# Two-layer diffusion trunk on eight cores: the order of attention units within a head, and how far values follow scores

**Trace summary.** How to read it: one execution, slowest core, us unless ns; L and a number is a source line. 1 busy time by engine, 2 the same in 40 slices (tenths; PEclk the granted TensorE clock), 3 DMA queues, 4 the chain that set the end, 5 groups by cost and what they waited for, 6 DMA issues and landing times.

```text
span 2815.8 us, 47079 instructions; the slowest of 8 cores (2791.4 to 2815.8 us)
## 1 busy us (share of the span) xinstructions
PE 2327.9 (83%) x13072; PEld 1141.4 (41%) x13072; DVE 962.6 (34%) x1768; ACT 1333.5 (47%) x2547; POOL 603.3 (21%) x760
## 2 busy tenths in 40 slices
PE   0667748688888899999995777778888888999999
PEld 0222223244444347544442333445555443444444
DVE  2545423333334323232323776122222232323221
ACT  0555549789999411111112434777777771111110
POOL 5244311000010001101003663333233420110000
PEclk9988879899999999999997998899999889999999
DMA  8677679655447453531325331865445635423111
GB/s 142 137 142 136 110 117 137 116 123 110 103 120 183 144 173 100 132 107 38 99 74 144 94 94 42 101 74 89 87 90 81 110 88 172 146 60 90 53 53 53
DMA packets 292036, 299.98 MB, mean 107 GB/s; under 512 B 113424, under 2 KB 201616, under 8 KB 290832
## 3 DMA queue, kind: packets, MB, share of 16 engines
q1 hardware_dynamic: 146384, 220.63, 26.4%
q0 software_dynamic: 145408, 76.35, 22.3%
HBM read 316.20 MB, written 82.31 MB: 142 GB/s over the span
## 4 chain that ended last, share of the span: by engine, by line
PE 61%; issue 9%; ACT 9%; DVE 7%; DMA 6%; SPq 4%; POOL 3%; ACTq 0%; DVEq 0%; POOLq 0%
PE pb L1036 23%; PE pb L1056 11%; PE pb L945 6%; ACT arena L1172 6%; PE pb L910 4%; PE pb L906 4%; PE pb L832 4%; PE pb L938 4%; PE pb L962 2%; POOL arena L1661 2%; SPq L1766 1%; DMA arena<-qa_s 1%; DMA arena<-xT 1%; SPq L1756 1%; DMA xs<-arena 1%
## 5 line engine op out<-in xcount | busy, mean ns | idle before, releaser
L1172 ACT ACTIVATE arena<-pb 128x512 bf16<-128x512 f32 (+2 forms) x1568 | 803.0, 612 | 125.9 <-PE pb L910 64.5
L1036 PE MATMUL pb<-arena 128*128 128x512 bf16 (+1 forms) x3168 | 652.2, 369 | 2.5 <-DVE arena L754 2.3
L945 PE MATMUL pb<-arena 128*128 128x512 bf16 (+5 forms) x1136 | 377.2, 353 | 157.3 <-POOL arena L1661 89.4
L1036 PEld LDWEIGHTS pb<-arena 128*128 128x128 bf16 x3168 | 310.7, 98 | 341.8 <-issue 8.6
L1236 ACT ACTIVATE arena<-pb 128x512 bf16<-128x512 f32 (+1 forms) x198 | 113.5, 573 | 534.7 <-PE pb L1036 534.5
L704 POOL TENSOR_TENSOR arena<-arena 128x512 bf16<-128x512 f32 (+1 forms) x152 | 150.2, 993 | 929.4 <-PE pb L1036 577.1
L910 PE MATMUL pb<-arena 128*128 128x512 bf16 (+5 forms) x880 | 325.2, 382 | 11.6 <-DMA arena<-qb_s 9.3
L1056 PE MATMUL pb<-arena 128*128 128x512 bf16 (+1 forms) x1584 | 324.5, 367 | 5.9 <-DVE arena L1508 5.9
L832 PE MATMUL pb<-arena 128*128 128x512 bf16 (+1 forms) x936 | 245.7, 413 | 70.2 <-DVE arena L754 44.2
L1508 DVE TENSOR_TENSOR arena<-pb,arena 128x512 bf16<-128x512 f32 (+1 forms) x198 | 131.0, 662 | 493.0 <-PE pb L1036 472.1
L938 PE MATMUL pb<-arena 128*128 128x129 bf16 x2304 | 240.5, 230 | 17.0 <-ACT arena L1172 15.7
(11 more groups left out here) (124 smaller groups left out, 2134.1 us busy)
## 6 DMA issues: line engine op xcount, KB each, us to landing
arena<-xs SPq DMA_DIRECT2D x288, 256.0 KB, 3.2
arena<-l_ada_w POOLq DMA_DIRECT2D x48, 512.0 KB, 7.6
xs<-arena SPq DMA_DIRECT2D x96, 256.0 KB, 2.3
arena<-xT SPq DMA_DIRECT2D x88, 256.0 KB, 4.1
wg_s<-l_ffn_w_gate POOLq DMA_DIRECT2D x44, 256.0 KB, 6.8
wd_s<-l_ffn_w_down POOLq DMA_DIRECT2D x44, 256.0 KB, 6.6
arena<-wg_s SPq DMA_DIRECT2D x44, 256.0 KB, 4.6
arena<-wd_s SPq DMA_DIRECT2D x44, 256.0 KB, 10.1
```

What stands on the lines that cost most here:

```text
L945: ins = e.matmul(pb[bb][:, c0:c1], v, P[:, off:off + c1 - c0], start=(first and i == 0), stop=fin, skip_group_check=True)
L1036: ins = e.matmul(pb[b][:, 0:N], w[:, fs, c * 128:(c + 1) * 128], h[:, c, 0:N], start=(c == 0), stop=(c == 7))
L1172: e.activation(PT[l][g % 6][:, 0:width], pb[b][:, 0:width], AF.Exp, scale=SC[kind]).then_inc(FREE_A[b].h, FREE_A[b].up((l, 'u', g)))
```

**Old kernel.**

- time, median of 3: 2813.46 us (2808.73 to 2822.48)
- profiled execution, its own time: 2817.38 us
- its span, slowest of 8 cores: 2815.8 us
- TensorE matmul busy: 2327.9 us (83%)
- ScalarE busy: 1333.5 us (47%)
- VectorE busy: 962.6 us (34%)
- GpSimd busy: 603.3 us (21%)

**Reference program.**

```python
def even_mixer(h, hc, p, rows, cols, need_ctx):          # layer 0
    ...
    o_a = from_blocks(lax.map(lambda qb: dense_attend(qb, k_all, v_all, scale_a), to_blocks(q_a)))
    ...
    o_b = neighbourhood_attention(q_b, k_b, na_heads(vn), kc_b, vc_b, idx, bias)
    o = jnp.concatenate([o_a.reshape(b, s, -1), o_b.reshape(b, s, -1)], axis=-1) @ p['w_out']
    ...

def windowed_gqa_latent(q, k, v, k_ctx, v_ctx, sink):    # layer 1, C
    ...
    valid = ((s_pos[:, None, :] >= 0) & (s_pos[:, None, :] < s)
             & (jnp.abs(t[:, :, None] - s_pos[:, None, :]) <= GQA_WINDOW))
    ...
    p = jax.nn.softmax(jnp.concatenate([s_band, s_ctx, s_sink], axis=-1), axis=-1).astype(v.dtype)
    ...

def diff_attend(q, k, v, lam, scale):                    # layer 1, D
    s = jnp.einsum('bqhcd,bkhcd->bhcqk', q, k).astype(jnp.float32) * scale
    p = jax.nn.softmax(s, axis=-1)
    w = (p[:, :, 0] - lam * p[:, :, 1]).astype(v.dtype)
    return jnp.einsum('bhqk,bkhe->bqhe', w, v)
```

**Patch.** The plan of units is reordered. For each head, the two context units of the short stream come first, then the long stream's units with the masked ones of the short stream spread evenly between them. The first head keeps the old order, and the last head of the last chunk of layer 1 has its masked units at the end. The values of a masked unit come 4 steps behind its scores in layer 0 (other units 3) and 5 in layer 1 (others 2), and never ahead of the values of the unit before them in their stream; the step of a stream's last values (`done`) now sets its drain. The bias tables of B (EBAT) are made one head earlier, and their store to memory follows three steps after. The units, their sizes and all arithmetic stay as they were.

```diff
--- before.py
+++ after.py
@@ -261,13 +261,36 @@
                         hf = h % 2 if kind in ('B', 'D') else h // 4
                         self.qslot.append((hf, half[hf] % (2 if l == 0 else 4)))
                         half[hf] += 1
-                    us = stream_units(kind, ci)
-                    self.first[s] = len(self.units)
-                    for i, u in enumerate(us):
-                        self.units.append((s, i == 0, i == len(us) - 1, *u))
+                ua, ub = [[(s - 1 + k, i == 0, i == n - 1, *u) for i, u in enumerate(us)] for k, us, n in
+                          [(k, us, len(us)) for k, us in enumerate([stream_units(x, ci) for x in (('A', 'B') if l == 0 else ('D', 'C'))])]]
+                if (self.pos.get(ci), h) == (0, 0):
+                    self.units += ua + ub
+                elif l == 1 and (ci, h) == (ords[-1], 7):
+                    self.units += ub[:2] + ua + ub[2:]
+                else:
+
+                    self.units += ub[:2]
+                    rest = ub[2:]
+                    for i, u in enumerate(ua):
+                        self.units.append(u)
+                        k = (i + 1) * (len(rest) + 1) // (len(ua) + 1)
+                        while len(ub) - 2 - len(rest) < k:
+                            self.units.append(rest.pop(0))
+                    self.units += rest
         self.G = len(self.units)
         self.cstart.append(self.G)
         self.last = {u[0]: g for g, u in enumerate(self.units) if u[2]}
+        self.first = {u[0]: g for g, u in enumerate(self.units) if u[1]}
+
+        self.vat, self.vstep, before = {}, {}, {}
+        for g, u in enumerate(self.units):
+            kind = self.streams[u[0]][0]
+            st = max(g + ((LA + 1 if l == 0 else 5) if u[4] else LA), before.get(kind, 0) + (1 if u[1] else 0))
+            assert st < g + 6
+            before[kind] = st
+            self.vat.setdefault(st, []).append(g)
+            self.vstep[g] = st
+        self.done = {s: self.vstep[g] for s, g in self.last.items()}
 
         self.jobs, self.at = [], {}
 
@@ -291,7 +314,7 @@
         g = self.G + LA
         self.NFS = 2 + l
         self.fstep = {g: 0, g + 1: 1} if l == 0 else {g: 0, g + 1: 1, g + 4: 2}
-        g += 2 if l == 0 else 5
+        g += 2 if l == 0 else 6
         for m in range(8):
             for k in range(8):
                 todo.append((g, ('O', ords[-1], m), k, 8))
@@ -299,7 +322,7 @@
         if l == 1:
             for s, (kind, ci, h) in enumerate(self.streams):
                 if kind == 'D' and h % 2 == 1:
-                    todo.append((self.last[s] + LA + 9, ('T', ci, h // 2), 0, 1))
+                    todo.append((self.done[s] + 9, ('T', ci, h // 2), 0, 1))
 
         nk = ('F', l, 0)
         u0, u1 = self.cstart[nci - 1], self.cstart[nci]
@@ -340,10 +363,11 @@
 
         self.fin1, self.fin2, self.dss, self.dob = {}, {}, {}, {}
         for s, (kind, ci, h) in enumerate(self.streams):
-            g = self.last[s] + LA
+            g = self.done[s]
             self.fin1.setdefault(g, []).append(s)
             if kind != 'D' and h % 2 == 1:
-                self.fin2.setdefault(g + 2, []).append(s)
+                after = [self.done[x] for x in range(s + 1, len(self.streams)) if self.streams[x][0] == kind][:1]
+                self.fin2.setdefault(min([g + 2] + [max(x - 1, g) for x in after]), []).append(s)
             if kind == 'D' and h % 2 == 1:
                 self.dss.setdefault(g + 2, []).append(s)
                 self.dob.setdefault(g + 4, []).append(s)
@@ -354,8 +378,8 @@
         if l == 0:
             for s, (kind, ci, h) in enumerate(self.streams):
                 if kind == 'A' and self.pos[ci] == 0:
-                    self.EBAT[self.first[s] + 8] = h
-                    self.spq.setdefault(2 if h < 2 else self.first[s - 4] + 12, []).append(('lib', h))
+                    self.EBAT[self.first[s - 2 if h else s] + (14 if h else 8)] = h
+                    self.spq.setdefault(2 if h < 2 else self.first[s - 6 if h > 2 else 0] + (16 if h > 2 else 10), []).append(('lib', h))
         for s in range(len(self.streams)):
             self.spq.setdefault(self.first[s - 2] if s >= 2 else 0, []).append(('q', s))
         js = [j for j in self.jorder if j[0] == 'O']
@@ -1012,8 +1036,8 @@
                     up_and_gate(l, 0, A.fstep[g])
                 for ev in A.at.get(g, []):
                     job(*ev)
-                if 0 <= g - LA < G:
-                    values(g - LA)
+                for v in A.vat.get(g, []):
+                    values(v)
 
         def up_and_gate(l, ci, f):
             N = CH[ci][1]
@@ -1409,6 +1433,7 @@
                     kind, ci, h = A.streams[s]
                     if g in A.EBAT:
 
+                        hh, h = h, A.EBAT[g]
                         if h == 0:
                             e.wait_ge(NAM.h, NAM['m'])
                         if h >= 2:
@@ -1417,6 +1442,7 @@
                         e.wait_ge(EBX.h, EBX[h])
                         TT(EB[h % 2][:, 0:896], ebf[:, :], namt[:, 0:896], ALU.mult).then_inc(EBM.h, EBM.up((h, 0)))
                         TT(EB[h % 2][:, 896:1472], ebf[:, 192:768], namt[:, 896:1472], ALU.mult).then_inc(EBM.h, EBM.up((h, 1)))
+                        h = hh
                     if tabs and kind == 'B':
                         b = g % NS
                         if ci == 0:
@@ -1822,7 +1848,7 @@
                 if kind == 'B' and A.pos[ci] >= 1 and ci < 4:
 
                     p = [x for x in range(s) if A.streams[x][0] == 'B' and A.streams[x][1] < 4 and A.streams[x][2] % 2 == h % 2][-1]
-                    gl = [x for x in range(A.first[p], A.last[p] + 1) if A.units[x][4]][-1]
+                    gl = [x for x in range(A.first[p], A.last[p] + 1) if A.units[x][0] == p and A.units[x][4]][-1]
                     e.wait_ge(PM.h, PM[l, gl])
                     if A.pos[A.streams[p][1]] == 0:
                         e.wait_ge(EBS[h % 2].h, EBS[h % 2][6 + h % 2])
@@ -1838,12 +1864,10 @@
                 e.dma_start(out=libt[h % 2], in_=lib_d[:, h * 896:(h + 1) * 896]).then_inc(LIB[h % 2].h, LIB[h % 2].up(h))
 
             for g in range(A.END):
-                if l == 0 and g < A.G:
-                    s, first = A.units[g][:2]
-                    kind, ci, h = A.streams[s]
-                    if first and kind == 'B' and ci == 0:
-                        e.wait_ge(EBM.h, EBM[h, 1])
-                        e.dma_start(out=eb_d[h], in_=EB[h % 2]).then_inc(EBS[h % 2].h, EBS[h % 2].up(h))
+                if g - 3 in A.EBAT:
+                    h = A.EBAT[g - 3]
+                    e.wait_ge(EBM.h, EBM[h, 1])
+                    e.dma_start(out=eb_d[h], in_=EB[h % 2]).then_inc(EBS[h % 2].h, EBS[h % 2].up(h))
                 for ev in A.spq.get(g, []):
                     if ev[0] == 'q':
                         load_q(ev[1])
```

**After the run.** Run time went up by 1.2%.

The changed kernel takes 2850.08 us (2848.4 to 2853.68, 4 runs) against 2814.99 us before (2808.73 to 2822.48, 4 runs): a ratio of 1.0125, 95% interval 1.0098 to 1.0152. It is 35 us slower; 2785 us was forecast, in a range of 2737 to 2815. (One of the experiments, the new order with the old lag, had a disturbed die in all but one of its six runs; it is given by that one run and by the cores of the other die, the slowest of which took 2902 to 2920 us in all six.)

A forecast was written before the change was run, and what follows sets the result against it. ScalarE was taken to bound layer 0's attention, GpSimd's masking to cause TensorE's idle time in layer 1's. Gains of 20 us (layer 1) and 8 us (layer 0) gave 2813 - 20 - 8 = 2785 us, range 2737 to 2815.

The forecast's parts named there:

- What bounds before, and what goes: Layer 1's attention: GpSimd's masking makes TensorE idle, about 87 us of the stage; spreading masked units removes nearly all.
- Layer 0: Layer 0's attention, bound by ScalarE: drains fall two steps ahead of the next use, ScalarE's idle shrinks by 8 us.
- the spread as it was read: Masked units counted over the whole stream: two long units behind the last in layer 0, three in layer 1.
- the clock in layer 1 only: Layer 1's attention: granted clock stays near 0.9, since one long gap per head remains.
- Layer 1: Layer 1's attention: 87 us of waits removed, 67 us returned through drain waits, net gain 20 us.
- the collision as forecast: Layer 1: both streams' last values in one step, VectorE drains long first; 2.7 us per head, 85 us in all.
- the allowance that ScalarE's other work would hide part of it: Layer 1: ScalarE can use about half of the 85 us drain wait for exponentials in hand and logarithms.
- The other side: Layer 1: whole 85 us drain wait shows, lower clock costs 20 us, about 2831 us; slower had chance 0.11.

**Why the prediction was wrong.**

The main cause: at the seam between two heads, the last masked values of the short stream (B or C) and the next head's first short values are one step apart (about 0.55 us in layer 0), and both need the same accumulator bank. Its drain (a copy of 0.69 us on VectorE and a logarithm of 0.59 us on ScalarE, behind up to three exponentials, 1.57 us) lies between them, and TensorE stands still for 2.3 us on the mean in layer 0, 73 us in all, and 79 us in layer 1. With the next head's two context units moved three to five units back, and nothing else, the kernel took 0.985 of the time before instead of 1.0125.

- **What bounds before, and what goes.** Said: layer 1's attention is held by waits for GpSimd's masks, about 87 us, and these go. Right: 89.4 us before, none among the rows after, and with the longer lag alone in the old order 2.6 us were left.
- **Layer 0.** Said: its drains fall two steps ahead of the next use, so the stage gains 8 us. This is the step that failed by most: drain waits were put at nothing there. They were 73 us, and the stage lost 44 us. It rested on a misreading of the spreading rule: the rule counts the masked units that are left, not all, so it leaves two of five for the end of the head. That gives the drain one step instead of two. With the spread as it was read, the drain waits were still 34 us and the stage took 635.8 us instead of 676.8 (632.5 before), which is no gain either. The whole kernel with that spread took 1.0069 of the time before, about 2834 us, so the misread rule explains only some 16 of the 65 us by which the forecast was off; the rest is that the drains were priced too low, or, in layer 0, at nothing.
- **A drain isn't only its own length.** The prediction priced VectorE's copy and never looked where the logarithm stands in ScalarE's program. The stage was read as bound by ScalarE (95% busy), hence safe from waits of TensorE. But waits are hidden only as long as the scores in hand last. Before, TensorE had waits of 0.6 us on the mean, under ScalarE's work. One of 2.3 us per head used up the scores in hand (there are four banks of them), and ScalarE fell to 90%. With only the logarithm moved two steps ahead in ScalarE's program, layer 0 got 32 of the 44 us back.
- **What a gap costs beyond itself.** In layer 0 the granted clock over 15 heads fell from 0.99 to 0.93; behind most of the long gaps it fell to its lower level, matmuls starting 0.43 us apart instead of 0.22. That is 10.0 us more of busy TensorE beside 14.4 us more of idle. The prediction had reckoned with the clock in layer 1 only, where it was already at 0.9.
- **Layer 1.** Said: 87 us removed, 85 us of drain waits, of which 67 us count, net gain 20. Measured: 79 us of waits and a gain of 11.2 us. The sign is right and the size is half, but this is luck, as it came by a different collision than the one named. Forecast were both drains in one step, with the copy behind the long drain; by the true plan the long drain has four steps (8 us of waits) and the short one has one, behind ScalarE's exponentials and, at odd heads, behind its wait of 3.2 us for VectorE's sum. The run that had the collision as forecast showed 107 us of waits, not 85, and lost 21 us in the stage: the copy's wait had been sized too small by a fifth, and the allowance that ScalarE's other work would hide part of it was wrong. That allowance was not consistent either: "about half" of 85 us would return some 43, and the sum used 67.
- **The other side.** The way named for a slower kernel, drain waits that show in full and a lower clock, is what happened, but it was looked for in layer 1, and came in layer 0. Slower by over 0.5% had a chance of 0.11, too little for a plan that set each head's next use one or two steps behind a drain.

Both parts of the change were told apart. The lag alone, in the old order, took 0.9875 of the time before (618.8 and 623.0 us in the two attentions). Putting the new order on top of that cost 58.0 us in layer 0 and 15.3 us in layer 1. The order alone, with the old lag, cost 37 us in layer 0 and 55 us in layer 1 against before. In the new order the longer lag gave 66.5 us in layer 1 and nothing in layer 0. What stands open: the lag alone did not bring all that it freed in layer 1 (26.5 us of the 87 us of waits it removed); its timeline shows ScalarE held for 3.1 us per odd head by VectorE's sum for the norm, 47 us in 15 waits, but no run moved that wait.

The Trainium skill, on the page Perfetto Trace Analysis, section Matmuls, advises to rotate independent groups of matmuls through different PSUM banks, so that one group's evacuation overlaps the next group's matmuls. The traces agree: here the group before and after the seam share one bank, and the evacuation shows as 73 us of waits; with three steps between them it shows as 22 us.

**What to carry to other kernels.**

When units of two accumulations are interleaved, write down for each accumulator the step of its last use and of its next first use, by running the plan rather than reading its rule, and compare the distance with the whole drain, on every engine that takes part, the queue ahead of it included. An engine's high busy share protects from waits elsewhere only while these are shorter than the work in hand: in layer 0, 65 us in 101 short waits went with 632.5 us, and 69 us in 55 longer ones (with the logarithm moved ahead) with 645.0 us. Take a change of order and a change of lag apart before both are kept: here the lag gave 1.25% in the old order, and with the new order on top the kernel was 1.25% slower than before.

**What the runs showed of the hardware.**

- In layer 0 the granted clock fell behind long gaps of TensorE. Over 15 heads the kernel before had 25 us of mask and exponential waits; its clock was at 1.00, the 2.4 GHz level, but for one stretch at the lower level (1.2 GHz), right behind its only wait of 2.0 us (mean 0.99). The changed kernel had 35.5 us of drain waits, 2.4 us on the mean, and ten such stretches, each right behind one of its 16 waits of 2.0 us or more (mean 0.93).
- Neither the sum nor the length of the gaps gives the clock by itself. In layer 1's attention the changed kernel and the one with the context units later both had 108 us of TensorE waits (medians of the cores), at a granted clock of 0.93 and 0.98. The former had 30 drain waits of 2.5 us on the mean, the latter groups of waits with means of 0.8 to 1.4 us. But the kernel before had 111 us there, mostly waits of 1.1 us for masks, and a clock of 0.92.
- An exponential of 128x512 takes 0.60 us when ScalarE has waited for it, and each further one in a row adds 0.48 us (a row of three takes 1.57 us). With 55 waits of ScalarE instead of 25, 15 heads took 10.7 us more of busy ScalarE for the same work. The Trainium skill, page ScalarE: Activation LUTs, section What ACT_TABLE_LOAD costs, has it that ACTIVATEs back to back overlap by about 93 ns; the trace agrees roughly, with about 115 ns.
